# PEER query projection in three fp32r products, with routed indices in unread columns of the split h

**Profiler page.** The page is one execution under the profiler, slowest core; times in us unless marked ns, Lnnn a source line. Parts: engine busy times, 40 slices in busy tenths (PEclk is TensorE's granted clock), DMA queues, the critical chain, the costliest instruction groups (busy, mean ns, idle before and its releaser), DMA issues. The chain is left out here.

```text
span 5107.8 us, 65046 instructions
## 1 busy us (share of the span) xinstructions
PE 4532.6 (89%) x21936; PEld 3683.4 (72%) x21936; DVE 3305.9 (65%) x7092; ACT 1289.2 (25%) x2094; POOL 872.2 (17%) x742
## 2 busy tenths in 40 slices
PE   6998788889999888999789987898899998889996
PEld 4567655568999886777646776556698998777775
DVE  1577652212799897888726775522138989878887
ACT  1021130212333332333300211302123333323332
POOL 2010020000000124444320100200010002244442
PEclk9998889989999999999999988998899999999998
DMA  4220121222655679999732201202235556799996
GB/s 133 70 54 16 44 59 73 99 74 92 200 193 190 221 266 376 383 386 379 279 113 62 69 1 53 91 33 99 83 127 189 184 189 243 278 370 374 382 387 251
DMA packets 430554, 915.51 MB, mean 179 GB/s; under 512 B 68921, under 2 KB 255114, under 8 KB 428106
## 3 DMA queue, kind: packets, MB, share of 16 engines
q1 hardware_dynamic: 330314, 561.36, 32.1%
q0 software_dynamic: 84160, 294.75, 15.8%
q10 hardware_dynamic: 15808, 56.11, 2.7%
HBM read 800.39 MB, written 111.65 MB: 179 GB/s over the span
## 5 line engine op out<-in xcount | busy, mean ns | idle before, releaser
L3011 PE MATMUL ps<-hh,uh 128*128 128x384 f32 x2048 | 712.9, 348 | 24.8 <-DVE ul L2646 24.5
L3011 PE MATMUL ps<-hh,ul 128*128 128x384 f32 x2048 | 691.2, 338 | 0.0
L3011 PE MATMUL ps<-hl,uh 128*128 128x384 f32 x2048 | 691.1, 337 | 0.0
L3102 PE MATMUL ps<-vh,zh 128*128 128x512 f32 x1536 | 487.3, 399 | 87.4 <-DVE zl L2877 87.1
L3102 PE MATMUL ps<-vl,zh 128*128 128x512 f32 x1536 | 479.0, 393 | 0.0
L3102 PE MATMUL ps<-vh,zl 128*128 128x512 f32 x1536 | 478.5, 393 | 0.0
L3143 POOL DMA_INDIRECT rows<-peer_u,ht x194 | 245.7, 1267 | 1277.7 <-DVE ht L2666 1015.3
L2985 ACT CAST vh<-vraw 128x1024 fp32r<-128x1024 f32 x256 | 269.3, 1052 | 671.9 <-DMA vraw<-peer_v 667.9
L3011 PEld LDWEIGHTS ps<-hh,uh 128*128 128x128 f32 x2048 | 390.1, 190 | 36.9 <-DVE ul L2646 33.1
L3102 PEld LDWEIGHTS ps<-vh,zh 128*128 128x128 f32 x1536 | 285.6, 191 | 174.2 <-DVE vl L2874 99.2
L2874 DVE TENSOR_TENSOR vl<-vraw,vh 128x1024 fp32r<-128x1024 f32 x256 | 313.1, 1223 | 146.8 <-ACT vh L2985 145.5
(11 more groups left out here) (580 smaller groups left out, 7545.8 us busy)
## 6 DMA issues: line engine op xcount, KB each, us to landing
raw<-peer_ut SPq DMA_DIRECT2D x256, 512.0 KB, 3.9
vraw<-peer_v SPq DMA_DIRECT2D x256, 512.0 KB, 5.9
acts<-ht SPq DMA_DIRECT2D x256, 192.0 KB, 1.9
gates<-gates_out ACTq DMA_DIRECT2D x12, 4096.0 KB, 15.8
ht<-gates SPq DMA_DIRECT2D x64, 768.0 KB, 7.3
acts<-acts SPq DMA_DIRECT2D x256, 192.0 KB, 5.5
wb<-w_in SPq DMA_DIRECT2D x8, 2048.0 KB, 8.1
wb<-peer_wq SPq DMA_DIRECT2D x8, 2048.0 KB, 8.0
```

What stands on the lines that cost most here:

```text
L3011: last = nc.tensor.matmul(g.ps[:, A_BANK + slot % 2, 0:DTOK], u, h2[y][:, k, :], start=(k == 0 and m == 0), stop=(k == KD - 1 and m == 2))
L3102: last = nc.tensor.matmul(g.ps[:, 2 * t + half, :], z, v[:, half * 512:(half + 1) * 512], start=(first and m == 0), stop=(final and m == 2))
```

**Timings so far.**

- median of three runs: 5120.74 us (5108.02 to 5124.11)
- the profiled execution's own time: 5109.62 us
- its span in the trace: 5107.8 us
- TensorE (matmul) busy: 4532.6 us, 89%
- VectorE busy: 3305.9 us, 65%
- ScalarE busy: 1289.2 us, 25%
- GpSimd busy: 872.2 us, 17%
- mean granted TensorE clock: 0.942

**Reference program.**

```python
def peer_block(h, wq, sub_keys, u, v):
    n = h.shape[0]
    q = (h @ wq).reshape(n, PEER_HEADS, 2, PEER_QDIM // 2)        # wq: 1024 x 2048
    s = jnp.einsum('nhcd,hckd->nhck', q, sub_keys).astype(F32)
    s_top, i_top = lax.top_k(s, PEER_TOPK)                        # 16 of 128
    cand = (s_top[:, :, 0, :, None] + s_top[:, :, 1, None, :]).reshape(n, PEER_HEADS, PEER_TOPK * PEER_TOPK)
    cidx = (i_top[:, :, 0, :, None] * N_KEYS + i_top[:, :, 1, None, :]).reshape(n, PEER_HEADS, PEER_TOPK * PEER_TOPK)
    best, pos = lax.top_k(cand, PEER_TOPK)
    eidx = jnp.take_along_axis(cidx, pos, axis=-1).reshape(n, PEER_HEADS * PEER_TOPK)
    gate = jax.nn.softmax(best, axis=-1).reshape(n, PEER_HEADS * PEER_TOPK)
    act = jax.nn.gelu(jnp.einsum('nd,ned->ne', h, u[eidx]).astype(F32), approximate=False)
    return jnp.einsum('ne,ned->nd', (gate * act).astype(h.dtype), v[eidx])
```

**Modification.** The projection no longer uses the shared `channel_major` routine. A new function `peer_queries` splits all 520 columns of `ht` and each query tile's weights into a high part (ScalarE's cast) and a low part (VectorE's subtraction), in a ring of three weight tiles, and sums high x high, high x low and low x high. `h2` is now 520 columns wide; the expert tiles read columns 128 to 512 of it, and its first 128 columns are not read after the projection. In those lie `hfirst` and the routed indices of two prompt tiles; the third's lie where `rTb` was. `rT` and the copy to `rTb` in each round of gate blocks are gone, and VectorE waits for the tile's indices (`rt_ready`) in their place.

```diff
-        f.h2 = [keep(f"h{x}", [P, KD, DTOK], FP32R) for x in "hl"]
+        f.h2, = region(("h2", [P, 2, KD, TOK], FP32R))
+        f.plain = keep("h2_holes", [P, 2, KD, TOK])
-        f.rT = keep("routeT", [P, 3, DTOK])
-        f.hfirst = keep("hfirst", [P, D])
...
-        channel_major(g, "pq", pq, g.ht, KD, 512, 4, evac, ahead=ahead, loaded=pq_in)
+        peer_queries(g, l, d, f, pq, pq_in, keys_in, split, load_u)
...
+def peer_queries(g, l, d, f, pq, pq_in, keys_in, h_high, load_u):
...
+            for j in range(2, 4):
+                sp.wait_ge(w_low, (j - 1) * PER)
+                sp.dma_start(g.wb[:, j % 2], pq(j)).then_inc(pq_in[j % 2], 16)
+                for n in range(UT // 2):
+                    load_u(sp, (j - 2) * (UT // 2) + n)
...
+            def high(n):
+                act.wait_ge(pq_in[n // PER % 2], 16 * (n // (2 * PER)) + 16)
+                if n >= PQ_RING:
+                    act.wait_ge(full, n - PQ_RING + 1)
+                nc.scalar.copy(f.pq_high[:, n % PQ_RING], raw_piece(n)).then_inc(w_high, 1)
+
+            for k in range(KD):
+                nc.scalar.copy(h2[:, 0, k, :], g.ht[:, k, 0:TOK]).then_inc(h_high, 1)
+                if k == 0:
+                    high(0)
+            for n in range(1, HC):
+                high(n)
+                if n % 2 == 0:
+                    act.wait_ge(full, n)
+                    evac("scalar", n - 1).then_inc(free_a, 1)
...
+            def low(n):
+                dve.wait_ge(w_high, n + 1)
+                nc.vector.tensor_tensor(f.pq_low[:, n % PQ_RING], raw_piece(n), f.pq_high[:, n % PQ_RING].bitcast(FP32),
+                                        ALU.subtract).then_inc(w_low, 1)
+
+            for k in range(KD):
+                dve.wait_ge(h_high, k + 1)
+                nc.vector.tensor_tensor(h2[:, 1, k, :], g.ht[:, k, 0:TOK], h2[:, 0, k, :].bitcast(FP32),
+                                        ALU.subtract).then_inc(h_low, 1)
+                if k == 0:
+                    low(0)
+            for n in range(1, HC):
+                low(n)
+                if n % 2 == 1:
+                    dve.wait_ge(full, n)
+                    evac("vector", n - 1).then_inc(free_v, 1)
...
+            for n in range(HC):
+                pe.wait_ge(w_low, n + 1)
+                if n >= 4:
+                    pe.wait_ge(free_a if n % 2 else free_v, (n - 4) // 2 + 1)
+                for k in range(KD):
+                    if n == 0:
+                        pe.wait_ge(h_low, k + 1)
+                    for m, (x, y) in enumerate(TERMS):
+                        w = (f.pq_high if x == 0 else f.pq_low)[:, n % PQ_RING, k, :]
+                        for u in range(2):
+                            last = nc.tensor.matmul(g.ps[:, 2 * (n % 4) + u, 0:HALF_TOK], w,
+                                                    h2[:, y, k, u * HALF_TOK:(u + 1) * HALF_TOK],
+                                                    start=(k == 0 and m == 0), stop=(k == KD - 1 and m == 2))
...
+    holes = f.plain[:].rearrange("p a k n -> p (a k) n")[:, :, 0:P]
+    hfirst = holes[:, KD:2 * KD]
...
-    rTb = hts.take(3, 2 * GB)
+    rTs = [holes[:, 0:3], holes[:, 3:6], hts.take(3, P)]
...
-                            dve.wait_ge(rt_block, it + 1)
+                            dve.wait_ge(rt_ready, it + 1)
+                        rTb = rTs[it]
...
-                    nc.scalar.copy(rT[:, :, (t - 1) * P:t * P],
+                    nc.scalar.copy(rTs[t - 1],
                                    g.ps[:, T_BANK, 0:3 * P].rearrange("p (a n) -> p a n", a=3)).then_inc(rt_ready, 1)
-                act.wait_ge(rt_ready, DT)
                 with act.Fori(0, NBLK // 2) as it:
-                    act.wait_ge(hot_ready, it * (2 * GQ) + 2 * GQ)
-                    nc.scalar.copy(rTb, rT[:, :, ds(it * (2 * GB), 2 * GB)]).then_inc(rt_block, 1)
...
-                            last = nc.tensor.matmul(g.ps[:, A_BANK + slot % 2, 0:DTOK], u, h2[y][:, k, :],
+                            last = nc.tensor.matmul(g.ps[:, A_BANK + slot % 2, 0:DTOK], u, h2[:, y, k, P:T],
...
-                        pe.wait_ge(hot_ready, Q + (2 * GQ + 1))
+                        pe.wait_ge(hot_ready, Q + 1)
```

More of the change, by code:

```diff
@@ L2411 @@
 TERMS = ((0, 0), (0, 1), (1, 0))
+PQ_RING = 3
 class Carver:
@@ L2459, in peer_buffers @@
             ("atf", [P, 2, PJ], FP32), ("gsmall", [P, 2, PH], FP32))
+        *_, f.pq_high = region(("pqT_", [P, HC, TOK], FP32), ("keysT_", [P, HC, NK], FP32), ("wh", [P, PQ_RING, KD, P], FP32R))
         f.gates_out, = region(("gates_out", [P, 2, NK, GB], FP32))
@@ L2468, in peer_buffers @@
             f.wb = inner.enter_context(g.buffer("wb", [P, 2, KD, 512], FP32))
+            f.pq_low = inner.enter_context(g.buffer("wl", [P, PQ_RING, KD, P], FP32R))
         f.u2 = [keep("uh", [P, UT, KD, P], FP32R), keep("ul", [P, 2, KD, P], FP32R)]
@@ L2519, in peer, with raw_piece, evac, _ @@
         nc.all_engine_barrier()
+def peer_queries(g, l, d, f, pq, pq_in, keys_in, h_high, load_u):
+    nc = g.nc
+    h2, qT, keysT = f.h2, f.qT, f.keysT
+    PER = 4
+    with stage(g, "h_low", "w_high", "w_low", "full", "free_v", "free_a") as (
+            block, h_low, w_high, w_low, full, free_v, free_a):
+        def raw_piece(n):
+            return g.wb[:, n // PER % 2, :, n % PER * P:(n % PER + 1) * P]
+        def evac(kind, n):
+            return copy(g, kind, halves(qT[:, n:n + 1, :]), g.ps[:, 2 * (n % 4):2 * (n % 4) + 2, 0:HALF_TOK])
+        @block.sync
+        def _(sp):
+            sp.dma_start(keysT[:].rearrange("p x k -> p (x k)"),
+                         d["peer_keys"][ds(l, 1), :, :].rearrange("a p n -> p (a n)")).then_inc(keys_in, 16)
+            for j in range(2, 4):
[3 more added lines that the diff above has]
+                    load_u(sp, (j - 2) * (UT // 2) + n)
+        @block.scalar
+        def _(act):
+            def high(n):
[12 more added lines that the diff above has]
+                    evac("scalar", n - 1).then_inc(free_a, 1)
+            act.wait_ge(full, HC)
+            evac("scalar", HC - 1).then_inc(free_a, 1)
+        @block.vector
+        def _(dve):
+            def low(n):
[13 more added lines that the diff above has]
+                    evac("vector", n - 1).then_inc(free_v, 1)
+        @block.tensor
+        def _(pe):
+            for n in range(HC):
[11 more added lines that the diff above has]
+                                                    start=(k == 0 and m == 0), stop=(k == KD - 1 and m == 2))
+                last.then_inc(full, 1)
@@ L2536, in value @@
         return a.bitcast(FP32)
-    h2, raw, rT, qT, keysT, s, cand, best = f.h2, f.raw, f.rT, f.qT, f.keysT, f.s, f.cand[:], f.best[:]
+    h2, raw, qT, keysT, s, cand, best = f.h2, f.raw, f.qT, f.keysT, f.s, f.cand[:], f.best[:]
     top, topi, topf, at, atf, small = f.top[:], f.topi[:], f.topf[:], f.at[:], f.atf[:], f.small[:]
@@ L2542, in peer_experts @@
     zhigh, zlow = f.z2
-    za, gates_out, other, hfirst = f.acts, f.gates_out, f.other, f.hfirst
+    za, gates_out, other = f.acts, f.gates_out, f.other
+    holes = f.plain[:].rearrange("p a k n -> p (a k) n")[:, :, 0:P]
+    hfirst = holes[:, KD:2 * KD]
     hrep = cand.rearrange("p h n -> p (h n)")[:, 0:D].rearrange("p (k n) -> p k n", k=KD)
@@ L2609, in peer_experts @@
         with stage(g, "vec", "u_high", "u_low", "a_full", "gelued", "scored", "s_back", "exped", "turned", "rt_ready",
-                   "rt_block", "hot_ready", "multiplied", "emptied", "v_high", "v_low", "gated", "z_high", "z_low",
+                   "hot_ready", "multiplied", "emptied", "v_high", "v_low", "gated", "z_high", "z_low",
                    "y_done", "added",
@@ L2615, in peer_experts @@
                 block, vec, u_high, u_low, a_full, gelued, scored, s_back, exped, turned, rt_ready,
-                rt_block, hot_ready, multiplied, emptied, v_high, v_low, gated, z_high, z_low,
+                hot_ready, multiplied, emptied, v_high, v_low, gated, z_high, z_low,
                 y_done, added,
@@ L2665, in dot @@
                     dve.wait_ge(row_in[row_slot(count_used[0])], row_landed(count_used[0]))
-                    nc.vector.tensor_tensor_reduce(row, row, hfirst[:], 1.0, 0.0, ALU.mult, ALU.add,
+                    row = row.rearrange("p (k n) -> p k n", k=KD)
+                    nc.vector.tensor_tensor_reduce(row, row, hfirst, 1.0, 0.0, ALU.mult, ALU.add,
                                                    row_dots[:, j:j + 1]).then_inc(row_used, 1)
@@ L2894, in _ @@
             def _(act):
-                act.sem_inc(hot_ready, 2 * GQ)
                 for w in range(UT):
@@ L2927, in _ @@
                 act.wait_ge(first_turned, 1)
-                nc.scalar.copy(hfirst[:].rearrange("p (a n) -> p a n", a=2), g.ps[:, S_BANK + 2:S_BANK + 4, :]
+                nc.scalar.copy(hfirst.rearrange("p (a k) n -> p a k n", a=2),
+                               g.ps[:, S_BANK + 2:S_BANK + 4, :].rearrange("p a (k n) -> p a k n", n=P)
```

**After the run.** The kernel now needs 1.1% less time.

| | before | after |
|---|---|---|
| median | 5122.42 us (5108.02 to 5131.19) | 5060.55 us (5055.02 to 5074.51) |
| ratio | | 0.9886, 95% interval 0.9861 to 0.991 |
| the profiled execution's own time | 5109.62 us | 5062.02 us |
| TensorE busy | 4532.6 us | 4492.0 us |
| VectorE busy | 3305.9 us | 3345.4 us |

The kernel became faster by 62 us by the medians, 1.1% by the ratio. TensorE is busy for 40.6 us less, VectorE for 39.5 us and ScalarE for 28.5 us more.

The account below looks back on a forecast made before the run. TensorE was taken to bound the query projection and VectorE the gate blocks. From 5121 us, 28 us came off for the projection (14 a layer) and 15 for the gate blocks, giving 5078 us, range 5056 to 5102.

Parts of the forecast that it names:

- The products' price: Query projection: an fp32r product of 260 columns takes about 0.122 us, 768 take 94 us, saving 18 to 19 us a layer.
- The rival that would have made it slower: Projection: 0.19 us weight loads can't hide behind 260 columns, over 30 us more a layer, about 5175 us; chance 0.08 slower.
- The start of the projection: First projection tile waits for the split of h and its weights, about 6.3 us; an estimated 4 us lost.
- The gate rounds: Gate blocks, VectorE-bound: removing the routed indices' copy ends 23.4 us of waiting in six blocks, 15 us counted as gain.
- The stage behind the gates: Stage after the gate blocks: has its own limits but should merely begin earlier; no gain or loss counted.

**Why the prediction was right in direction and range, and where it missed.**

The forecast was 43 us less; the medians gave 62 us less (5122.42 to 5060.55 us). The measured time lies 4.5 us above the lower end of the range that was given: both parts of the gain were where the forecast saw them, and both were larger.

**Main cause.** The gain has two parts, each of which comes without the other. With the old gate rounds put back into the changed kernel, it took 5087.98 us against 5117.65 before (ratio 0.9945, 0.9923 to 0.9966): 30 us of the gain remained. That is the projection in three fp32r products (high x high, high x low, low x high) in place of one fp32 product, TensorE-bound, which fell from 112.0 to 93.5 us a layer. With only the copy of the routed indices taken out of the old kernel, the kernel took 5084.0 us against 5117.65 (ratio 0.9926, 0.9901 to 0.9951): the stretch from the routing's last transposes to the first product with v fell from 285.8 us in each layer to 273.0 and 273.2.

**The products' price: right.** The forecast took 0.122 us for an fp32r product of 260 columns, by the spacing of products of 384 and 512 columns, and so 18 to 19 us less a layer. The trace shows 0.120 us from start to start at a granted clock of 1.00, and 18.5 us less. In the old kernel one fp32 product of 260 columns took 112.0/256 = 0.44 us, or 4.0 times the 0.109 us that 260 columns cost at 0.42 ns each (by the spacings of fp32r products, 0.173 us at 384 columns and 0.227 at 512, also at a granted clock of 1.00, 2.4 GHz). By the Trainium skill, page "FP8 and Floating Point Precision", section "TensorE Precision Notes", a true fp32 product is four passes through the array; this trace agrees in time. Three fp32r products cost 93.5/256 = 0.365 us against 0.44.

**The rival that would have made it slower: did not occur.** It was that a weight load, 0.19 us in the records, can't hide behind 260 columns, so that a product costs 0.19 us. Loads overlap instead: two took 0.31 us from the first's start to the second's end, and products began every 0.12 us.

**The start of the projection: right in kind, too dear.** Waiting for the split of h and of the first weights was put at 4 us. TensorE waited 5.19 us at that place and 2.67 before: 2.5 us. The longer pause had a price that the forecast left out: behind it the granted clock was 0.50, 1.2 GHz, and the first 12 products took 2.76 us, some 1.3 us more than at 0.12 us each; behind the shorter pause of the old kernel it was 1.00. These 1.3 us lie within the 93.5 us, and without them 768 products at 0.120 us would have taken 92 us: that the stage met the forecast's 94 us so closely is in part luck, as a product's price was put a little too high and the slow clock at nothing. The splits of the later weights stayed hidden, with TensorE busy for 93.70 of 93.70 us. From the projection to the last transposes of the routing, 0.8 and 0.6 us more were gained. In all the projection's part was 16.8 and 16.6 us a layer where 14 were forecast.

**The gate rounds: mis-sized, the step that failed.** VectorE had waited 23.4 us for the copies in six rounds, and the forecast counted 15 us of it as time. The stretch gave 12.7 and 12.4 us, 25 us in both layers: more than the wait itself. The discount had no row behind it. VectorE was the bound there, and its waiting became time: when only the first round's wait was put back, 3.6 of 4.8 us did (one execution), and with all of the copies and waits back, 12.3 and 12.1 us of time stood against 11.5 and 11.6 us of waiting. What came with the wait shows in the old kernel's windows of 4 us around the second round's copy (columns: length, TensorE, weight loads, VectorE, ScalarE, GpSimd busy, granted clock, DMA share, GB/s):

```profile
1744.00:1748.00 4.00, 3.75 (x27) 3.43 (x27) 3.57 (x9) 1.67 (x4) 0.16 (x1) 1.00 0.03 10
1748.00:1752.00 4.00, 1.07 (x7) 0.75 (x5) 1.32 (x5) 1.59 (x3) 0.78 (x1) 1.00 0.68 144
1752.00:1756.00 4.00, 3.46 (x14) 3.47 (x15) 4.00 (x11) 0.59 (x1) 0.00 (x0) 0.60 1.04 429
```

While VectorE waits, TensorE runs out of one-hots, and behind that pause its granted clock has a mean of 0.60 for 4 us: most of them at 1.2 GHz, the rest at 2.4 GHz. The changed kernel at the same place:

```profile
1726.00:1730.00 4.00, 3.76 (x28) 3.44 (x26) 4.00 (x11) 1.43 (x3) 0.60 (x1) 1.00 0.74 183
1730.00:1734.00 4.00, 3.76 (x27) 3.44 (x26) 4.00 (x11) 1.36 (x3) 0.00 (x0) 1.00 1.02 390
```

There is no pause, and the clock stays at 1.00, 2.4 GHz. The slow clock cost VectorE little: it was busy for all of the 4 us at 0.60, and then waited once for TensorE:

```profile
1757.26 1.11 DVE L2848 TENSOR_SCALAR ht<-tables,ht 128x128 f32<-128x128 f32 x4 [0.46 <-PE ps L3085]
```

The old kernel has such a wait of 0.5 us in each round, 1.4 us a layer, and the changed kernel 1.0 us. So of the 1 us by which the stretch's gain exceeds the 11.7 us of waiting in the first layer, the pause and the slow clock together account for 0.4; the rest is within what the stretch moves between executions.

**The stage behind the gates: it begins earlier, as forecast.** In the first pair of traces it was 5.8 us longer in each layer, which looked like a part of the gain being given back. The old kernel run again took 581.8 and 581.3 us for it where its first trace had 576.1 and 579.8, and the changed kernel 581.9 and 585.7. So no loss is shown; a small one, some 3 us a layer by the means of all traces, is not excluded. The forecast's sum left it out.

**What to carry to other kernels.**

Price a product by the distance between starts at two widths, not by a record's duration: the fixed part and the price of a column then give a third width within some per cent. Where an engine is busy 96% of a stage, as VectorE was here, count a wait of that engine as time at nearly its full length (here 12.7 us of time for 11.7 us of waiting in the first layer); discount it only when a row shows what else would hold the engine. Where a change puts a wait ahead of TensorE's work, look at the granted clock of the products behind it too. Before a difference of a few us in an untouched stage is explained, trace the same kernel twice.

**What the runs showed of the hardware that was not expected.**

Two products that share a weight tile each have a weight load in the records, yet start 0.12 us apart like products with different weights. A pause of 2.67 us ahead of the old projection left the granted clock at 1.00, and one of 5.19 us ahead of the new one was followed by 0.50. Behind the projection the granted clock falls to 0.50, 1.2 GHz, in both kernels, after a pause of TensorE of 2.5 us in the kernel before and 2.3 us in the changed one: from about 1220.4 to 1234 us in the kernel before, and from about 1206.2 to 1213 us in the changed one, where TensorE had by then been busy again for over 2 us. So the length of the pause alone doesn't tell. In time this is little: from the last product of the projection to the last transposes the changed kernel gains 0.8 us in the first layer.
